# First slots, rotary tables and unit boundaries of a one-layer encoder block rearranged

## The edit

The first eight x tiles get a buffer each (three buffers from tile 8 on, as before), five of them in the memory that the second pair's NA bias takes later; the weights are loaded a little sooner, the NA bias later. Transposes of tiles 0 to 19 use the banks of the attention outputs and V of the first three slots those of the scores, which lie idle then. In slots 0 to 7 K and Q are copied out one place sooner in the lists of VectorE and ScalarE, and the loads of V go ahead of the second bias. The rotary tables are made in slots 0 to 3, kept in quarter size, and widened by the load. In the dilated steps GpSimd issues `arrange` instead of SyncE, VectorE does half the rotation of steps 5 to 7 and the ones in `vd`, rotates ahead of masking, V is projected eight steps behind instead of nine, and the second pair's units go 4, 16, 1 by stride (before 16, 4, 1).

```diff
-DIL_ORDER = (2, 1, 0)
+DIL_ORDER = ((2, 1, 0), (1, 2, 0))
...
-VLAG = 9
+VLAG = 8
...
+BOTH = (5, 6, 7)
...
+def x_buf(t):
+    return t if t < 8 else (t - 8) % 3
+def x_last(t):
+    return t - 8 if t < 11 else t - 3
...
+                ang = [sb(pht, f"ang{i}", [128, 512], F32) for i in range(2)]
+                rc = [sb(pht, f"rc{i}", [128, 512], F32) for i in range(2)]
...
+                    xe = [sb(phx, f"xe{i}", [128, D], F32) for i in range(5)]
...
+                    posi = [sb(pha, f"posi{i}", [128, 512], I32) for i in range(2)]
+                    kf = sb(pha, "kf", [128, 512], F32)
+                    ki = sb(pha, "ki", [128, 512], I32)
...
-    cs_d = nc.dram_tensor("cs_keep", [NG, 4, 32, 2, 512], F32).ap()
+    cs_d = nc.dram_tensor("cs_keep", [2, 4, 32, 2, 512], F32).ap()
...
+        def t_ring(t):
+            return (OB, ob) if t < 20 else (PJ, pj)
+        def v_ring(n):
+            return (SC, sc) if n < 3 else (PJ, pj)
...
+        def by_residue(bank, g):
+            return bank[:, :].rearrange("p (r j) -> p r j", r=2) if DILS[g] == 16 else bank[:, :]
...
             def load_norm_x(t):
                 if t < NT:
-                    i = xr.take(w, t)
-                    e.dma_start(out=xb[i][:], in_=x_d[t * 128:(t + 1) * 128, :]).then_inc(x_in[i].up(("x", t), by=16), 16)
+                    i = x_buf(t)
+                    w.wait_ge("free", "x", x_last(t))
+                    e.dma_start(out=xall[i][:], in_=x_d[t * 128:(t + 1) * 128, :]).then_inc(x_in[i].up(("x", t), by=16), 16)
...
             def load_pos(half):
-                w.wait_ge("pos_read", half - 1)
-                w.wait_ge("V_kept", 7)
-                w.wait_ge("projV", 7, 3)
-                for k in range(4):
-                    e.dma_start(out=posi[32 * k:32 * k + 32, :],
-                                in_=pos_d[0:1, 1024 * k + 512 * half:1024 * k + 512 * half + 512].partition_broadcast(32)).then_inc(
-                        pos_in.up(("pos", half), by=16), 16)
+                e.dma_start(out=posi[half][:], in_=pos_d[half]).then_inc(pos_in[half].up(("pos", half), by=16), 16)
...
             def keep_cs(half, tab):
                 w.wait_ge("cso", half, tab)
-                for q in range(4):
-                    src = cst_out[2 * half + tab][32 * q:32 * q + 32, :].unsqueeze(1).broadcast_to([32, 4, 512])
-                    e.dma_start(out=cs_d[2 * q + half, :, :, tab, :].rearrange("r f j -> f r j"), in_=src).then_inc(
-                        cso_out.up(("cs_kept",), by=16), 16)
+                e.dma_start(out=cs_d[half].rearrange("q f a j -> (q f) a j")[:, tab, :], in_=(rc, ang)[tab][half][:]).then_inc(
+                    cso_out.up(("cs_kept",), by=16), 16)
...
+                if p == 0:
+                    w.wait_ge("an", 7)
...
-                    e.dma_start(out=cs[i][:, :, :], in_=cs_d[n].rearrange("r f a t -> (r f) a t")).then_inc(cs_in[i].up(("cs", dc), by=16), 16)
...
             load_norm_x(0)
+            e.dma_start(out=cst[:], in_=cst_d[:, :]).then_inc(const_in.up(("const",), by=16), 16)
+            load_pos(0)
             e.dma_start(out=identb[:], in_=identb_d[:, :]).then_inc(ident_in.up(("ident",), by=16), 16)
             e.dma_start(out=gmix[:], in_=grows_d[0:1, :].partition_broadcast(128)).then_inc(gmix_in.up(("gmix",), by=16), 16)
-            for t in range(1, 7):
+            for t in range(1, 8):
                 load_norm_x(t)
-            e.dma_start(out=cst[:], in_=cst_d[:, :]).then_inc(const_in.up(("const",), by=16), 16)
+            load_pos(1)
             for m in range(N_NA + NLAG + 1):
                 if 2 <= m < 10:
                     keep_v(m - 2)
-                if m == 9:
-                    load_bias(1, 0)
                 if 3 <= m < 11:
                     load_v(m - 3)
-                if m == 9:
-                    load_bias(1, 1)
                 if m == 10:
                     load_v(8)
                 if 10 <= m <= N_NA:
                     load_v(m - 1)
-                if m < 7:
+                if m in (9, 10):
+                    load_bias(1, m - 9)
+                if m < 6:
                     for j in range(4):
-                        load_norm_x(4 * (m + 1) + j + 3)
-                if m < 2:
-                    load_bias(0, m)
-                if m == 3:
+                        load_norm_x(4 * (m + 1) + j + 4)
+                if m in (1, 2):
+                    load_bias(0, m - 1)
+                if m == 4:
+                    for half in range(2):
+                        for tab in range(2):
+                            keep_cs(half, tab)
+                if m == 28:
+                    w.wait_ge("cs_kept")
                     e.dma_start(out=dmask[:], in_=dmask_d[:, :]).then_inc(dmask_in.up(("dmask",), by=16), 16)
-                if m in (10, 13):
-                    load_pos((m - 10) // 3)
                 if 10 <= m < 32 and m % 3 == 2:
                     keep_aT((m - 11) // 3)
-                if 18 <= m < 22:
-                    keep_cs((m - 18) // 2, m % 2)
...
-            for dc in range(NLAG + 1):
-                arrange_after(dc)
...
-                if dc < N_DIL:
-                    arrange_after(dc)
...
             def scale_y(value, src):
                 i = ysr.take(w, *value)
+                w.wait_ge("cs_kept")
                 w.wait_ge("recip", *value)
...
-                for half in range(2):
+                for half in range(1 if dc in BOTH else 2):
...
+            def arrange(u, part, cols, dc):
...
+            def arrange_after(dc):
+                u, P, g, n = unit(dc)
+                if g == 0 and n in (3, 7):
+                    arrange(u, n // 4, slice(2048 * (n // 4), 2048 * (n // 4) + 2048), dc)
+                elif n == 7:
+                    arrange(u, 0, slice(0, SEQ), dc)
...
-                if t == 1:
+                if t == 0:
                     e.dma_start(out=wqk[0][:], in_=wN_d[0].rearrange("p (k n) -> p k n", k=8)).then_inc(wqk_in[0].up(("wqk", 0), by=16), 16)
-                if t == 4:
+                if t == 2:
                     e.dma_start(out=wv[:], in_=wNV_d.rearrange("p (k n) -> p k n", k=8)).then_inc(wv_in.up(("wv",), by=16), 16)
             for m in range(N_NA + NLAG + 1):
...
-            for i in range(6):
-                e.memset(vd[i][:], 1.0).then_inc(pool_done.up(("vd_ones", i)), 1)
+            w.wait_ge("recip", "na", N_NA - 1)
...
             for dc in range(NLAG + 1, N_DIL + DLAG + 2):
                 if dc < N_DIL:
                     rotate(dc)
+                    arrange_after(dc)
...
             def transpose_norm(t):
-                bk = banks[PJ + pj.take(w, "T", t)][:, :].bitcast(BF16)
+                first, ring = t_ring(t)
+                bk = banks[first + ring.take(w, "T", t)][:, :].bitcast(BF16)
...
             def proj_v(n, i):
-                bk = banks[PJ + pj.take(w, "V", n, i)]
+                first, ring = v_ring(n)
+                bk = banks[first + ring.take(w, "V", n, i)]
...
-                        w.wait_ge("y", "dil", 23, hi)
+                        w.wait_ge("y", "dil", 23 if n % 2 else 19, hi)
...
-                    if m < 8 and i == 3:
-                        q_out(m)
                     if 1 <= m < 9 and i in (0, 2):
                         v_out_(m - 1, i)
                     if m < 7:
                         if i % 2:
                             norm_out(4 * (m + 1) + i)
                         norm_square(4 * (m + 1) + i + 2)
+                    if m < 8 and i == 2:
+                        q_out(m)
...
-                if m == 17:
+                if m == 3:
                     tables()
...
+                if dc - 2 in BOTH:
+                    w.wait_ge("rot", dc - 2, 0)
...
+            def add_half(dc):
+                n = unit(dc)[3]
+                w.wait_ge("na_end")
+                w.wait_ge("t", dc, 1)
+                o = AB[:, 1, :].rearrange("p (r j) -> p r j", r=16)[:, :, 32 * n:32 * n + 32]
+                a = tt_[tr_.held(dc, 1)][:, 0, :].rearrange("p (j r) -> p r j", r=16)
+                b = tt_[tr_.held(dc, 0)][:, 1, :].rearrange("p (j r) -> p r j", r=16)
+                e.tensor_tensor(out=o, in0=a, in1=b, op=ALU.add).then_inc(
+                    dve_done.up(("rot", dc, 1), ("free", "t", dc, 0), ("free", "t", dc, 1)), 1)
+            def ones():
+                w.wait_ge("na_end")
+                w.wait_ge("na_exp", 4 * N_NA - 1)
+                w.wait_ge("y", "na", N_NA - 1, 1)
+                w.wait_ge("recip", "na", N_NA - 1)
+                for i in range(6):
+                    e.memset(vd[i][:, :, 64:128], 1.0).then_inc(dve_done.up(("vd_ones", i)), 1)
...
+            for step in range(11):
+                angles(0, step)
             for t in range(5):
                 norm(t)
...
-                    if 12 <= m < 18:
-                        angles((m - 12) // 3, 4 * (m % 3) + i)
-                    if m < N_NA and i == (2 if m < 8 else 1):
```

(103 more changed lines are left out.)

## What the kernel has to compute

```python
a = rms_norm(h, g_mix)                                  # h: 4096 tokens x 1024, f32
qa, ka, va, qd, kd, vd, gate_na, gate_dil = split(a @ w_in)
y_na = neighborhood_attention(qa, ka, va, rpb)          # 8 heads of 64, 8x16 window on a 64-wide grid
y_dil = dilated_attention(rotary(qd), rotary(kd), vd)   # 3 groups x 4 heads, (window, stride):
                                                        # (128, 1), (512, 4), (2048, 16); merged by softmax sums
h += (sigmoid(gate_na) * (y_na @ W_A) + sigmoid(gate_dil) * (y_dil @ W_B)) @ w_out
h += relu(rms_norm(h) @ w_up)**2 @ w_down               # 1024 -> 4096 -> 1024
h += sigmoid(rms_norm(h) @ w_g) * (p @ w_p)
out = rms_norm(h)
```

## The kernel as it stood

| what | value |
|---|---|
| time of three runs | 2333.15, 2338.66, 2533.49 us (median 2338.66) |
| profiled execution | 2340.39 us, span of its slowest core 2339.3 us (core 7; the eight lie from 2293.9 to 2339.3) |
| TensorE busy in the span | 2124.5 us (91%) |
| VectorE, ScalarE, GpSimd busy | 1040.0, 823.6, 672.4 us |
| TensorE busy, 0 to 20 us and 20 to 40 us | 4.05 and 8.86 us |
| TensorE busy, 280 to 300 and 320 to 340 us (NA) | 13.19 and 14.18 us |
| TensorE busy, 480 to 500 us (dilated, first boundary) | 9.82 us |
| TensorE busy, 960 to 980 us (MLP) | 20.00 us |
| GpSimd busy, 660 to 680 and 700 to 720 us | 17.55 and 18.73 us |
| GpSimd, issuing one DMA (the first wqk load) | 0.78 us |

### One profiled run, no edit

The page is one execution under the profiler, slowest core; times in us unless marked ns, Lnnn a source line. Parts: engine busy times, 40 slices in busy tenths (PEclk is TensorE's granted clock), DMA queues, the critical chain, the costliest instruction groups (busy, mean ns, idle before and its releaser), DMA issues.

```text
span 2339.3 us, 36672 instructions; the slowest of 8 cores (2293.9 to 2339.3 us)
## 1 busy us (share of the span) xinstructions
PE 2124.5 (91%) x12464; PEld 1039.9 (44%) x12464; DVE 1040.0 (44%) x1480; ACT 823.6 (35%) x1352; POOL 672.4 (29%) x673
## 2 busy tenths in 40 slices
PE   4777788768988887999999999999999999999898
PEld 2333444335554553444444444444444444444343
DVE  4554867634864563423423422432432432431424
ACT  4445777414344363222322321321321331330322
POOL 4441323754466323202302401401401400400301
PEclk9988989889998998999999999999999999999999
DMA  7635998587767648744655565565574674464543
GB/s 213 194 86 140 184 225 169 120 145 167 159 146 163 135 127 280 218 172 145 190 223 163 168 242 166 154 242 143 170 250 154 144 274 154 135 239 160 147 154 99
DMA packets 155973, 406.92 MB, mean 174 GB/s; under 512 B 77072, under 2 KB 101648, under 8 KB 126992
## 3 DMA queue, kind: packets, MB, share of 16 engines
q1 hardware_dynamic: 82000, 350.55, 45.1%
q0 software_dynamic: 6208, 37.23, 11.1%
q10 hardware_dynamic: 67584, 16.79, 4.6%
HBM read 370.44 MB, written 67.11 MB: 187 GB/s over the span
## 4 chain that ended last, share of the span: by engine, by line
PE 73%; DMA 8%; issue 5%; DVE 4%; ACT 3%; POOL 3%; SPq 3%; DVEq 0%; ACTq 0%; POOLq 0%
PE bank L1097 19%; PE bank L1111 19%; PE bank L1125 5%; PE bank L1135 4%; PE bank L1058 4%; PE bank L1063 4%; DMA s_cs<-cs_keep 3%; PE bank L947 3%; PE bank L857 2%; PE bank L1071 2%; PE bank L933 2%; PE bank L867 2%; DMA y_keep<-s_yst 2%; SPq L507 2%; DVE s_bz L1429 1%
## 5 line engine op out<-in xcount | busy, mean ns | idle before, releaser
L1111 PE MATMUL bank<-s_slot,s_uT 128*128 128x512 bf16 x2048 | 443.3, 379 | 0.0
L1097 PE MATMUL bank<-s_cT,s_slot 128*128 128x512 bf16 x1792 | 387.9, 379 | 0.0
L1111 PEld LDWEIGHTS bank<-s_slot,s_uT 128*128 128x128 bf16 x2048 | 200.4, 98 | 241.6
L790 POOL TENSOR_SCALAR s_stat<-s_stat 128x1 f32<-128x1 f32 x96 | 27.7, 289 | 950.3 <-ACT s_junk L1316 947.4
L1603 DVE TENSOR_TENSOR s_uT<-s_sg 128x512 bf16<-128x512 f32 x256 | 177.2, 692 | 269.2 <-ACT s_sg L1349 269.2
L1316 ACT ACTIVATE s_junk<-s_hh 128x1024 bf16<-128x1024 f32 x96 | 101.3, 1055 | 547.4 <-DVE s_hh L1581 513.5
L1581 DVE TENSOR_TENSOR s_hh<-bank,s_hh 128x512 f32<-128x512 f32 x128 | 88.3, 690 | 417.0 <-PE bank L1111 373.6
L1097 PEld LDWEIGHTS bank<-s_cT,s_slot 128*128 128x128 bf16 x1792 | 175.3, 98 | 211.4
L1349 ACT ACTIVATE s_sg<-bank 128x512 f32<-128x512 f32 x256 | 152.8, 597 | 302.1 <-PE bank L1097 298.6
L709 POOL TENSOR_TENSOR s_AB<-s_t 128x512 bf16<-128x512 f32 x96 | 170.3, 1795 | 172.3 <-DVE s_t L1487 132.4
L933 PE MATMUL bank<-s_aT,s_wdl 128*128 128x512 bf16 x768 | 194.0, 400 | 18.1 <-DVE s_t L1487 13.4
(11 more groups left out here) (105 smaller groups left out, 2657.5 us busy)
## 6 DMA issues: line engine op xcount, KB each, us to landing
s_slot<-wSb SPq DMA_DIRECT2D x192, 1024.0 KB, 6.2
wSb<-wS POOLq DMA_DIRECT2D x24, 1024.0 KB, 13.4
s_cs<-cs_keep SPq DMA_DIRECT2D x48, 512.0 KB, 6.2
s_xb<-x SPq DMA_DIRECT2D x32, 512.0 KB, 5.1
s_hh<-x SPq DMA_DIRECT2D x8, 2048.0 KB, 16.9
out<-s_hh SPq DMA_DIRECT2D x32, 512.0 KB, 8.9
s_bias<-rpbx SPq DMA_DIRECT2D x8, 1472.0 KB, 15.9
aT_keep<-s_aT SPq DMA_DIRECT2D x8, 1024.0 KB, 8.4
```

Source lines behind the costliest of these rows:

```text
L1097: m = e.matmul(bk[:, :], lhsT=wu[:, fc % 4, kc, :], rhs=(cT if g < NG - 1 else mxT)[:, kc, :], start=(kc == 0), stop=(kc == 7))
L1111: m = e.matmul(bks[tt][:, :], lhsT=uT[:, fc, tt * 128:(tt + 1) * 128], rhs=wd[:, k, :], start=(fc == 0), stop=(fc == 31))
```

## On the chip

New time over old: 1.0258, so slower.

The changed kernel took 2398.0 us (median of four runs, 2388.1 to 2401.4), the kernel before 2350.2 us as the median of its four runs; the ratio is 1.0258, with a 95% interval of 1.0227 to 1.0290.

The account below looks back on a forecast made before the run. With the MLP part keeping TensorE busy, only TensorE's idle time in the first 920 us could be won: 35 + 8 + 25 = 68 us off 2338.7, about 2271 us, 2238 to 2312 in eight cases of ten.

Parts of the forecast that it names:

- With GpSimd issuing, the tables come in time: Dilated steps: SyncE, waiting to rearrange, can't issue the next table load; moving that issue to GpSimd frees it; within 25 us.
- The dilated steps: Dilated part: of 61.4 us of TensorE waits behind rotary and for the accumulator, 25 us saved, GpSimd becoming the limit.
- the chain's 59 us on table loads and 36 us on SyncE's rearranging: Dilated steps: 6.3% and 3.8% of the 940 us chain, laid to SyncE unable to issue loads while waiting to rearrange.
- First slots and NA: Up to 240 us, 38 us less about 3 for table operations, 35 net; in neighbourhood attention 8 us of table-caused idle time.
- The eight x buffers: First slots: eight buffers instead of three lift the hold on x loads; 20 of 26.4 us waiting for normalised tiles saved.
- waits for banks of Q and K: First slots: separate banks end most bank waits up to slot 3; 10 of TensorE's 25.4 us saved.
- that for the V load: First slots: TensorE waited 9.7 us once for a load of V queued behind the bias; 8 us saved.
- The way in which it was said to end slower: Dilated steps: 64 rearranging DMAs queue with GpSimd's rotations, first slots stay DMA-bound; about 2390 us; slower by over 2%: 0.03.

## Afterwards

### Why the prediction was wrong

The prediction was 2271 us (2238 to 2312), 68 us off the time before, and the kernel came out some 60 us slower, at 2398.0 us. **The main cause is the form of the rotary tables' load.** The change keeps the tables in quarter size and widens them in the load, by a source that repeats 32 rows four times in its outermost dimension. With that one load split into four loads of 32 partitions, and all the rest of the change kept, the kernel took 2300.5 us, 98 us less; with the repeated source put alone into the old kernel it took 1.041 times as long as before. The rest of the change is thus worth 1.5% (ratio 0.9848), some 36 us, about half of the 68 forecast.

- **The step that failed.** "With GpSimd issuing, the tables come in time." They came later than ever: VectorE's waits for them went from 41.5 us in 7 to 202.9 us in 26, and TensorE's behind rotary from 55.0 to 136.9 us. The prediction's sum has no term for the load's new form: its 512 KB didn't change, but its shape did. Whether the repeat or the shape costs was settled on the old kernel, which keeps four copies of each table in memory: copies 33 rows apart, so that the four stay a dimension of their own and no row is read twice, took 2434.3 us with 142.7 us of table waits; copies 32 rows apart, in the same notation, took 2330.1 us. The Trainium skill, in "DMA: Bandwidth & Descriptors", section "Rules for kernel authors", says that an outermost dimension of size c below 16, such as a leading zero-stride broadcast of c copies, confines the whole DMA to at most c of the sixteen engines. The first time agrees with it, and so does the trace: each slow load raised its semaphore once right after its issue and four times more much later, each fast one sixteen times late, and in the changed kernel they landed after a median of 14.7 us in place of 6.2 us. The second time agrees if the four adjoining copies went out as one dimension of 128 rows, as its sixteen raises suggest. Which engines carried the load is not shown by any run here.
- **The dilated steps, forecast 25 us shorter.** The stretch from the last score of neighbourhood attention (NA) to the first branch matmul got 99 us longer; four loads in place of the one gave back 92 us of it, and the full-size table loaded as 128 rows 101 us (stretches of 537.7, 445.4 and 436.8 us). So even without the slow load the gain is 2 us against the 438.7 us of before, and not 25. The prediction put the chain's 59 us on table loads and 36 us on SyncE's rearranging down to SyncE standing in its own way. With the full-size table and GpSimd rearranging, the seven longer table waits were still there (47.5 us), and some loads took up to 19.3 us to land. Giving the rearranging back to SyncE beside the four loads moved the time from 2300.5 to 2302.0 us, within the intervals. A share of the chain told where the time passed, not that it would go with its line. What makes these few loads late in the old form was not tried and stays open.
- **First slots and NA, forecast 35 and 8 us shorter.** Together 29 us came (last NA score at 400.4 us in place of 429.7 us, medians of eight cores), and 36 us with the four table loads (393.4 us): in the changed kernel the first table load was issued at 349 us, before that score. But the time didn't come where it was put. The first NA score, at the end of the first slots that stand alone, came only 7.7 us sooner (84.1 in place of 91.8 us); the other 21.6 us came after it, where NA and the later slots run together. The eight x buffers, forecast to save 20 us, show no gain where it was looked for: up to 240 us TensorE's waits for normalised tiles rose from 26.4 to 36.6 us. What of this is due to the buffers was not tried alone. Its waits for banks of Q and K fell by 17.1 us where 10 had been forecast, and that for the V load by 6.9 us where 8 had been. These terms were right in part and mis-sized.
- **The way in which it was said to end slower.** That was GpSimd's 64 issues of rearranging DMAs standing in line and landing late, for 2390 us. The number is close to what was measured by chance; the cause is another. GpSimd's issues took 0.49 us each, some 31 us in all and not 50, and the kernel with these issues and four table loads is the one at 2300.5 us. The rearranging DMAs did land later in the change (the 256 KB ones of k after a median of 10.2 us, before 6.0 us), but later still with the repeated source alone and SyncE issuing (11.9 us), and after 7.4 us with four table loads and GpSimd issuing: this came with the slow load.

### What to carry to other kernels

Cost a changed DMA by the shape of both sides, outermost dimension first, and not by its bytes alone: a table kept small and widened by a repeated leading dimension of four saved three quarters of a small write and lost some 100 us. Where rows must be repeated over partitions, issue one load for each copy, or keep the copies in memory so that all partitions lie in one even run. A load with a wait on the chain is to be read by its landing time, and if the profile lists none for it, by the wait of its reader or by the times at which its semaphore was raised.

### What the runs showed that was not expected

- 512 KB with 128 rows outermost landed after a median of 6.2 us, with four outermost after 14.7 us; the chain of the changed kernel stood up to 28 us on a load at a time, and SyncE's issue rose from 325 to 510 ns.
- The first kind of load raised its semaphore 16 times, the second five times, one of them within 0.5 us of its issue.
- Dimensions that adjoin in memory behaved as one: four copies 32 rows apart ran at 2330.1 us, 33 rows apart at 2434.3 us.
- GpSimd issued a rearranging DMA in 0.49 us, less than the 0.78 us of the weight load read before.
